# A two-layer hybrid trunk with mixture experts: gates' columns first, first-stage latents between inversion levels, and the first loads in another order

## The edit

The prompt's first two tiles and the constants are loaded first; the other tiles, the lower bounds, the two chunks and the gates' columns come behind the three weight columns, on a semaphore of their own, and TensorE's first column waits for the three columns alone. The lower bounds of layer 1 are computed at the start of the second stage. In every stage the gates' columns (unit `(6,)`) are the first token-major products, and the exponentials and the softplus that the gates need move from the start of gdn to levels; in gdn the first `gate_rows` stands before the norms. In the first stage alone the latents' squares, roots, scaling and rotation, which opened mla, stand between gdn's levels of inversion, in a buffer of the free expert slots.

```diff
@@ -83,7 +83,9 @@
-FIRST_UNITS = [4, 4]
+FIRST_UNITS = [5, 6]
+ALPHA_DONE = 2
@@ -488,9 +491,9 @@
-        TM_UNITS = [[((k,), u) for k in range(7) for u in range(2)],
-                    [unit for k in (0, 2, 4) for unit in (((k,), 0), ((k,), 1), ((k, k + 1), 2), ((k + 1,), 0), ((k + 1,), 1))]
-                    + [((6,), u) for u in range(3)]]
+        TM_UNITS = [[((k,), u) for k in (6, *range(6)) for u in range(2)],
+                    [((6,), u) for u in range(3)]
+                    + [unit for k in (0, 2, 4) for unit in (((k,), 0), ((k,), 1), ((k, k + 1), 2), ((k + 1,), 0), ((k + 1,), 1))]]
@@ -552,6 +555,9 @@
+        early_csq = span(slots, 0, 832).rearrange("p (t n) -> p t n", t=2)
+        early_rot = span(slots, 832, 128)
@@ -668,6 +674,9 @@
                 sp.dma_start(params, i.params[l:l + 1, :].to_broadcast([P, 776])).then_inc(q.params_ready, 16)
+            if l == g == 0:
+                first_chunks(sp, 0)
+                later_inputs(sp)
             e.until(20)
@@ -694,10 +703,19 @@
+        def later_inputs(sp):
+            sp.dma_start(x[:, 2:4, :], i.x_prompt[0, 2 * P:4 * P, :].rearrange("(t p) d -> p t d", p=P)).then_inc(early_c, 16)
+            for l in range(2):
+                for r in range(2):
+                    sp.dma_start(lb_rows[:, l, r:r + 1], i.hgrn_lower_bounds[l:l + 1, r * P:(r + 1) * P].rearrange("o p -> p o")).then_inc(early_c, 16)
+            sp.wait_ge(start_set, 1)
+            sp.dma_start(x[0:DEC, 4, :], i.x_sample[0]).then_inc(early_c, 16)
...
-                load_chunk(sp, early_w, l, k)
-            sp.dma_start(wba, weight_piece(i.w_in, l, IN_PIECES, 16 + len(TM_CHUNKS))).then_inc(early_w, 16)
+                load_chunk(sp, early_c, l, k)
+            sp.dma_start(wba, weight_piece(i.w_in, l, IN_PIECES, 16 + len(TM_CHUNKS))).then_inc(early_c, 16)
@@ -796,15 +814,9 @@
-            sp.dma_start(x[:, 0:4, :], i.x_prompt[0].rearrange("(t p) d -> p t d", p=P)).then_inc(start_loaded, 16)
+            sp.dma_start(x[:, 0:2, :], i.x_prompt[0, 0:2 * P, :].rearrange("(t p) d -> p t d", p=P)).then_inc(start_loaded, 16)
-            for l in range(2):
-                for r in range(2):
-                    sp.dma_start(lb_rows[:, l, r:r + 1], i.hgrn_lower_bounds[l:l + 1, r * P:(r + 1) * P].rearrange("o p -> p o")).then_inc(start_loaded, 16)
-            sp.wait_ge(start_set, 1)
-            sp.dma_start(x[0:DEC, 4, :], i.x_sample[0]).then_inc(start_loaded, 16)
-            first_chunks(sp, 0)
@@ -862,7 +874,7 @@
             pe.wait_ge(q.h_copy_a, n)
-            pe.wait_ge(early_w, 6 * 16 * (s + 1))
+            pe.wait_ge(early_w, 3 * 16 * (s + 1))
@@ -995,6 +1007,7 @@
+            pe.wait_ge(early_c, 16 * (6 + 3 * (s + 1)))
             for b in range(units_before(g, 0)):
@@ -1017,8 +1030,6 @@
             read_state(1)
-            for b in range(units_before(g, 6) + 3, units):
-                token_major(b)
             if n == 3:
@@ -1042,9 +1053,7 @@
-            pe.wait_ge(q.qk_ready, 8)
             pe.wait_ge(q.sum_read, 8)
-            pe.wait_ge(q.gates_ready, 1)
@@ -1054,6 +1063,7 @@
                 nc.tensor.matmul(ps[:, b, :], ones, ug, start=True, stop=True).then_inc(q.row_bank, 1)
+                pe.wait_ge(q.qk_ready, 8)
                 for h in range(GH):
@@ -1192,6 +1202,7 @@
             products(0)
+            pe.wait_ge(q.gates_ready, 1)
             products(1)
@@ -1649,6 +1660,13 @@
+            v.wait_ge(project.tm_read, n)
+            if g == 0:
+                v.wait_ge(project.params_ready, 16)
+            V.tensor_tensor(gg_[:, 0:n * GH].rearrange("p (t h) -> p t h", t=n), tm[:, 0:n, T_BA + 4:T_BA + 8],
+                            per_head(gdn_par[:, 4:8], n), ALU.add).then_inc(q.v_done, done.up())
+            assert done.n == ALPHA_DONE
@@ -1791,27 +1807,31 @@
-        def gdn_vector(v, l, g, e):
+        def gdn_vector(v, s, l, g, e):
...
-            ba = tm[:, 0:n, T_BA:T_BA + 8]
+            def h3(ap):
+                return ap.rearrange("p (h n) -> p h n", h=GH)
...
-            V.tensor_tensor(g3, ba[:, :, 4:8], per_head(gdn_par[:, 4:8], n), ALU.add).then_inc(q.alpha, 1)
-            v.wait_ge(q.bexp, 1)
...
-            v.wait_ge(q.soft, 1)
-            if g == 0:
-                v.wait_ge(q.nega, 1)
...
+            def gate_rows(a):
+                V.tensor_tensor(h3(ug), per_head(upto), heads(gg[:, a * GH:(a + 1) * GH]), ALU.mult).then_inc(q.ug_ready, 1)
+            v.wait_ge(q.gate_ready, 1)
+            gate_rows(0)
@@ -2012,8 +2026,33 @@
+            def latent_squares():
+                v.wait_ge(q.lat_sq, 1)
+                for k, (b, m) in enumerate(LATENT_PARTS):
+                    ins = V.tensor_reduce(ss[:, 8 + n * k:8 + n * k + n], early_csq[:, :, b:b + m], AX.X, ALU.add)
+                ins.then_inc(q.lat_sum, 1)
+            def latent_scaled():
+                v.wait_ge(q.lat_root, 1)
+                V.reciprocal(sr[:, 8:8 + 3 * n], sr[:, 8:8 + 3 * n]).then_inc(q.v_done, done.up())
+                v.wait_ge(q.v_done, done.n)
+                for k, (b, m) in enumerate(LATENT_PARTS):
+                    ins = V.tensor_tensor(early_csq[:, :, b:b + m], tm[:, 0:n, T_C + b:T_C + b + m], heads(sr[:, 8 + n * k:8 + n * k + n], m), ALU.mult)
+                ins.then_inc(q.v_done, done.up())
+            def latent_weighed():
+                v.wait_ge(q.v_done, done.n)
+                V.tensor_tensor(tm[:, 0:n, T_C:T_C + 416], early_csq, per_head(lora_gain, n), ALU.mult).then_inc(q.v_done, done.up())
+            def latent_turned():
+                v.wait_ge(q.v_done, done.n)
+                turn_latents(v, q, done, g, early_rot).then_inc(q.v_done, done.up())
...
-            gate_rows(0)
@@ -2050,6 +2089,15 @@
                 level(1, lv)
+                if s == 0:
+                    if lv == 0:
+                        latent_squares()
+                    elif lv == 1:
+                        latent_scaled()
+                    elif lv == 2:
+                        latent_weighed()
+                    elif lv == 3:
+                        latent_turned()
                 if g == 1:
@@ -2082,32 +2130,43 @@
-        def mla_vector(v, g, e):
+        LATENT_PARTS = ((0, 256), (256, 128), (384, 32))
+        def turn_latents(v, q, done, g, tmp_at):
+            n = len(HALVES[g])
+            cos, sin = (const(n_).rearrange("p (t n) -> p t n", t=NT)[:, 2 * g:2 * g + n, :] for n_ in ("cos", "sin"))
+            tmp = [tmp_at[:, k * 16 * n:(k + 1) * 16 * n].rearrange("p (t n) -> p t n", t=n) for k in range(4)]
+            kp = tm[:, 0:n, T_C + 384:T_C + 416]
+            return rope(v, q, done, (kp[:, :, 0:16], kp[:, :, 16:32]), (kp[:, :, 0:16], kp[:, :, 16:32]), cos, sin, tmp)
+        def mla_vector(v, s, g, e):
             q, done, n = mla, Count(), len(HALVES[g])
...
             tg = tm[:, 0:n, :]
             cos, sin = (const(n_).rearrange("p (t n) -> p t n", t=NT)[:, 2 * g:2 * g + n, :] for n_ in ("cos", "sin"))
+            if s == 0:
+                v.sem_inc(q.latent_ready, 1)
+            else:
+                e.until(now + 1)
+                v.wait_ge(q.csq, 1)
...
@@ -2529,27 +2588,29 @@
-            v.wait_ge(start_loaded, 7 * 16)
-            V.tensor_tensor(lb_t[:, 0:2], lb_rows[:, 1, :], lb_rows[:, 0, :], ALU.subtract).then_inc(start_set, 1)
-            v.wait_ge(start_set, 3)
-            V.scalar_tensor_tensor(lb_all[:, 1, 0:2], lb_t[:, 0:2], 0.0, lb_t[:, 2:4], ALU.min, ALU.subtract).then_inc(start_set, 1)
-            v.wait_ge(start_set, 4)
-            V.tensor_tensor(lb_all[:, 1, 2:4], lb_all[:, 1, 0:2], lb_t[:, 0:2], ALU.subtract)
-            V.tensor_scalar(lb_all[:, 1, 4:6], lb_all[:, 1, 0:2], -1.0, None, ALU.mult).then_inc(start_set, 1)
-            v.wait_ge(start_set, 5)
+            v.wait_ge(start_loaded, 2 * 16)
...
+                if s == 1:
+                    v.wait_ge(early_c, 9 * 16)
+                    V.tensor_tensor(lb_t[:, 0:2], lb_rows[:, 1, :], lb_rows[:, 0, :], ALU.subtract).then_inc(start_set, 1)
+                    v.wait_ge(start_set, 3)
+                    V.scalar_tensor_tensor(lb_all[:, 1, 0:2], lb_t[:, 0:2], 0.0, lb_t[:, 2:4], ALU.min, ALU.subtract).then_inc(start_set, 1)
+                    v.wait_ge(start_set, 4)
+                    V.tensor_tensor(lb_all[:, 1, 2:4], lb_all[:, 1, 0:2], lb_t[:, 0:2], ALU.subtract)
+                    V.tensor_scalar(lb_all[:, 1, 4:6], lb_all[:, 1, 0:2], -1.0, None, ALU.mult).then_inc(start_set, 1)
+                    v.wait_ge(start_set, 5)
...
-                gdn_vector(v, l, g, e)
+                gdn_vector(v, s, l, g, e)
...
-                mla_vector(v, g, e)
+                mla_vector(v, s, g, e)
@@ -2679,9 +2741,15 @@
+            a.wait_ge(q.v_done, ALPHA_DONE)
+            beta, gg, gt = (b[:, 0:n * GH] for b in (beta_, gg_, gt_))
+            A_.activation(gt, gg, ACT.Abs).then_inc(q.a_done, done.up())
+            a.wait_ge(q.a_done, done.n)
```

(107 more changed lines are left out.)

## The computation

```python
def trunk_layer(x, ...):
    h = rms_norm(x, p['norm_mix'])
    (a_qkv, a_z, a_beta, a_alpha, b_f, b_i, b_q, b_g, c_qa, c_kva, c_kpe) = jnp.split(h @ p['w_in'], ...)
    conv = silu(causal_conv(a_qkv, conv_buf, p['conv_w']))
    beta = jax.nn.sigmoid(a_beta)
    g = -jnp.exp(p['gdn_a_log']) * jax.nn.softplus(a_alpha + p['gdn_dt_bias'])
    o_a, new_gdn = gated_delta_chunked(aq, ak, av, g, beta, gdn_s0)
    o_a = rms_norm(o_a, p['gdn_norm']) * jax.nn.silu(a_z)
    log_f = jnp.logaddexp(jnp.log(lb), jnp.log1p(-lb) + jax.nn.log_sigmoid(b_f))   # lb of layer 0 is 0
    o_b, new_hgrn = hgrn2_chunked(silu(b_q), (1 - lb) * sigmoid(-b_f), b_i, log_f, hgrn_s0)
    qc = rms_norm(c_qa, p['mla_q_a_norm']) @ p['mla_w_q_b']
    ckv, kpe = rms_norm(c_kva, p['mla_kv_a_norm']), rope(rms_norm(c_kpe, p['mla_k_norm_rope']), pos)
    o_c = chunk_causal_attention(...)
    x = x + concat(o_a, o_b, o_c) @ p['w_out']
    return x + peer(rms_norm(x, p['norm_ffn']), ...), ...

def peer(x, w_query, sub_keys, expert_u, expert_v):
    ...                                      # top-k of product keys gives eidx and gate
    act = gelu(einsum('td,ted->te', x, expert_u[eidx]))
    return einsum('te,ted->td', gate * act, expert_v[eidx])
```

## Baseline

| | before |
|---|---|
| median of three runs | 3701.83 us |
| profiled execution | 3696.33 us |
| its span | 3694.5 us |
| PE busy | 2313.7 us (63%) |
| DVE busy | 2315.3 us (63%) |
| POOL busy | 2135.1 us (58%) |
| ACT busy | 784.2 us (21%) |
| HBM | 344 GB/s over the span |

### Profiler output for the unedited kernel

One profiled execution on the slowest core, in us unless ns is written; L12 is line 12 of the kernel. 1 busy time (PEld: TensorE's weight loads), 2 busy tenths in 40 slices (PEclk: granted clock), 3 DMA queues, 4 the chain that ended last, 5 costly groups with the idle time before them and its releaser, 6 DMA issues. The chain is left out here.

```text
span 3694.5 us, 40960 instructions
## 1 busy us (share of the span) xinstructions
PE 2313.7 (63%) x13200; PEld 1474.0 (40%) x13200; DVE 2315.3 (63%) x6515; ACT 784.2 (21%) x2109; POOL 2135.1 (58%) x2180
## 2 busy tenths in 40 slices
PE   7779478857799346656578558767799400333355
PEld 6668466635356035434245246544356100000011
DVE  3554987678714888877623798787723899444400
ACT  3322244222210423120210423222220410000000
POOL 0001354656655666667766665556656767677775
PEclk9889789878899678878689779778899755666587
DMA  4104789879999999999999999889999999999999
GB/s 169 38 19 162 295 314 356 328 293 361 347 359 409 391 348 410 390 351 408 381 408 409 406 356 399 308 312 374 364 371 409 382 354 410 409 409 404 410 409 359
DMA packets 356440, 1273.77 MB, mean 345 GB/s; under 512 B 44714, under 2 KB 51946, under 8 KB 351492
## 3 DMA queue, kind: packets, MB, share of 16 engines
q0 software_dynamic: 313344, 1140.99, 79.4%
q1 hardware_dynamic: 42884, 130.17, 9.4%
HBM read 1265.91 MB, written 4.31 MB: 344 GB/s over the span
## 5 line engine op out<-in xcount | busy, mean ns | idle before, releaser
L3120 POOL DMA_INDIRECT slots<-in_peer_expert_u,table x1010 | 991.7, 982 | 975.2 <-DVE table L2370 354.2
L3120 POOL DMA_INDIRECT slots<-in_peer_expert_v,table x1005 | 983.6, 979 | 449.7 <-issue 277.7
L1530 PE MATMUL ps<-slots,band 128*32 128x512 f32 x4020 | 717.2, 783 | 662.5 <-DMA slots<-in_peer_expert_v,table 583.7
L2497 DVE SCALAR_TENSOR_TENSOR slots<-slots,ps 128x1024 f32<-128x1024 f32 x557 | 662.6, 1217 | 154.4 <-DMA slots<-in_peer_expert_u,table 144.8
L1530 PEld LDWEIGHTS ps<-slots,band 128*32 128x32 f32 x4020 | 160.6, 129 | 1045.2 <-issue 1020.6
L2490 DVE SCALAR_TENSOR_TENSOR slots<-slots,xe 128x512 f32<-128x512 f32 x706 | 447.9, 687 | 55.4 <-DMA slots<-in_peer_expert_u,table 54.0
L901 PE MATMUL ps<-region_h,region_w 128*128 128x256 f32 (+1 forms) x1024 | 249.8, 402 | 13.5 <-DVE table L2461 13.5
L1470 PE MATMUL ps<-region_h,region_w 128*128 128x256 f32 (+1 forms) x1024 | 251.7, 399 | 0.0
L942 PE MATMUL ps<-arena,region_h 128*128 128x256 f32 (+5 forms) x1120 | 230.9, 384 | 22.6 <-ACT region_t L2659 18.8
L901 PEld LDWEIGHTS ps<-region_h,region_w 128*128 128x128 f32 x1024 | 199.9, 196 | 56.8 <-issue 13.7
L1470 PEld LDWEIGHTS ps<-region_h,region_w 128*128 128x128 f32 x1024 | 191.0, 191 | 75.7 <-issue 39.9
(11 more groups left out here) (502 smaller groups left out, 3823.3 us busy)
## 6 DMA issues: line engine op xcount, KB each, us to landing
region_w<-in_w_in SPq DMA_DIRECT2D x64, 512.0 KB, 7.1
region_w<-in_peer_w_query SPq DMA_DIRECT2D x64, 512.0 KB, 7.1
arena<-in_w_in SPq DMA_DIRECT2D x20, 1024.0 KB, 8.3
slots<-in_peer_expert_u,table POOLq DMA_INDIRECT x1010, 8.4
slots<-in_peer_expert_v,table POOLq DMA_INDIRECT x1005, 8.8
arena<-in_w_out SPq DMA_DIRECT2D x12, 1024.0 KB, 8.7
region_h<-in_w_out SPq DMA_DIRECT2D x4, 1024.0 KB, 7.8
region_v<-in_peer_sub_keys SPq DMA_DIRECT2D x8, 512.0 KB, 25.1
```

Source lines behind the costliest of these rows:

```text
L1530: mm = nc.tensor.matmul(ps[32 * j:32 * j + 32, 6 + half_, :], window(m % BAND, row), row_at((1, m), k.g)[:, half_ * 512:(half_ + 1) * 512] ...
L2497: V.scalar_tensor_tensor(rows, rows, 1.0, held, ALU.mult, ALU.mult, accum_out=own).then_inc(x_.u_free, 1)
L3120: G.indirect_dma_start(row_at(what, k.g), None, rows, bass.IndirectOffsetOnAxis(ap=numbers, axis=0)).then_inc(loaded[slot], 16)
```

## On the chip

Run time went down by 0.94%.

The changed kernel took 3664.12 us, the median of four runs (3662.38 to 3666.78), beside 3698.93 us of the kernel before (3695.13 to 3703.29): 34.8 us less, a ratio of 0.9906 with a 95% interval of 0.9893 to 0.9919. The profiled executions have spans of 3662.0 us and 3694.5 us.

The account below looks back on a forecast made before the run. No single engine bounds the kernel; expert gathers move most bytes but wait for the first stage's ids. Savings of 9 and 15 us, less 3 and 1 us, make 20 us: 3682 us, 8 times in 10 between 3666 and 3697.

Parts of the forecast that it names:

- The first stage: Work taken out before GpSimd's first gather lies on the path and moves everything behind it forward, 20 us in sum.
- First loads: Start of the first stage: half the prompt, without sample tile and lower bounds in front, saves 9 us.
- an earlier landing and a shorter chain: Start of the first stage: 4 us less landing and 3 us less of the chain on VectorE and ScalarE.
- a wait for the chunks: Start of the first stage: the first column no longer waits for the chunks, 2 us less.
- Levels: First stage's levels: the moved work costs 1 us there.
- Gate rows and latents: First stage's gdn and mla: TensorE's waits of 5.9 us and 9.8 us nearly go, 15 us; about 3 us shows between inversion levels.
- nothing in the later stages: Later stages: their gate work moves too, but dense phases run beside gathers nearly filling the DMA engines, so nothing is counted.
- The rival: Later dense phases: upset expert order costs three stages 8 us each, 24 us against 20, 3706 us; slower by over 0.2%: 0.05.

## Afterwards

### Why the prediction was right in direction and too small

**Main cause.** The time fell by 34.8 us (ratio 0.9906), and most of it comes from the gates' part, which acts in every stage: the gates' columns first, their exponentials and softplus moved from the start of gdn to levels, and no product unit left behind the levels. With this part alone the kernel took 3672.6 us beside 3700.7 us (ratio 0.9936, interval 0.9917 to 0.9955, 23.7 us). With the first loads and the first stage's latents changed and the gates as before it took 3691.4 us beside 3701.1 us (ratio 0.9977, interval 0.9961 to 0.9992, 8.5 us). The product of the two ratios is 0.9913, the whole change's is 0.9906 (interval 0.9893 to 0.9919), so the two gains add up within the noise.

**The first stage: the sum right, partly by luck.** The prediction took 20 us off the first stage, and GpSimd's wait for the first ids fell from 354.2 us to 335.0 us, 19.2 us. The terms miss by up to 5 us, and their errors cancel:

- First loads, priced at 9 us: the first column started 8.0 us earlier. Of this, 7 us were priced for an earlier landing and a shorter chain, and TensorE's first wait fell by 6.7 us (20.2 us to 13.5 us); VectorE's wait of 10.5 us for the sample tile is gone, it now waits 5.8 us for the constants. The other 2 us were priced for a wait for the chunks that the trace before does not have: its first column starts at 25.70 us, when the transposes before it (24.33 us, 1.44 us long) end.
- Levels, priced at 1 us more: from the end of the columns to the norms of gdn it became 2.4 us shorter (72.4 us to 70.0 us), and the columns themselves took 1.4 us less. This is the gates' part: alone it brings the norms 3.7 us earlier from the same first column, while first loads and latents without it leave the stretch from the first column to the norms as it was (129.3 us and 129.4 us).
- Gate rows and latents, waits of 5.9 us and 9.8 us, priced at 15 us less 3 us that would show again: the first wait is gone, the second is 3.8 us and now ends with VectorE's signal at the start of mla, not with the latents' work. These are 11.9 us of waits; from the norms of gdn to the turn of the latents the kernel needs 9.2 us less (97.8 us to 88.6 us). The latents moved alone shortened that stretch by 5.9 us, as much as their wait fell; the gates' part alone shortened it by 2.5 us only, though its wait was 5.9 us.

From the turn of the latents to the first gather 1.9 us were lost again. With the parts done apart the first gather came 10.9 us earlier (first loads and latents) and 3.9 us earlier (gates' part), 14.8 us in sum. Some of the difference goes with the clock: from the first transpose of the first stage's route to its first query column it takes 5.3 us at a clock of 1.00 before and in the whole change, but 6.2 us at 0.72 and 7.5 us at 0.63 in these two.

**Wrong: nothing in the later stages.** This step of the prediction failed: since their dense phases run beside gathers that nearly fill the DMA engines, the later stages' gate work was counted as nothing. Of the span's 32.5 us, 13.3 us came from behind the first gather. The parts done apart agree, one profiled execution each: behind the first gather the gates' part alone gained 20.4 us, the first loads and latents lost 7.3 us, which leaves 13.1 us. In the fourth stage the time from the last exponential of levels to the norms of gdn fell from 64.2 us to 54.9 us, while the DMA share in the first part of it was only 0.73 before and 0.69 after. The gathers do not run ahead of the dense phases there: POOL waits for slots that TensorE and VectorE free. These are its waits in the kernel before between 2262 and 2430 us (total, times, longest):

```profile
POOL slots L3120 <- DVE slots L2497: 14.6, 13, 3.5
POOL slots L3120 <- PE ps L1530: 14.5, 2, 12.2
POOL slots L3120 <- DVE slots L2490: 9.3, 5, 3.7
```

So a shorter dense phase there can end the kernel earlier, and a kernel that changes the order of the product units and little else shows it: its fourth stage's levels are 8.0 us shorter, and its span, 1.5 us behind at the fourth stage's first column, ends 5.4 us shorter. Over all its runs its ratio is 0.9984 (interval 0.9967 to 1.0002), so the size is not firm.

**The two parts of it.** The first is that no token-major unit (one set of columns of `w_in` for one tile of tokens) is left over behind the levels any more. Before, one unit of the two-tile stages and two of the three-tile stages were left there, on TensorE between products of the hgrn state that wait for each other. This is TensorE's timeline of the kernel before at the end of the fourth stage's levels (start, duration, line, shapes, count, idle before and what ended it):

```profile
2376.95 1.95 PE L942 MATMUL ps<-arena,region_h 128*128 128x8 f32 x16
...
2386.19 4.54 PE L942 MATMUL ps<-arena,region_h 128*128 128x8 f32 x32
2390.97 0.69 PE L973 MATMUL ps<-cst,region_w 128*128 128x128 f32 x2 [0.24 <-ACT region_t L2659]
...
2416.61 0.85 PE L1037 MATMUL ps<-arena,cst 128*128 128x288 f32 x1 [8.34 <-ACT arena L2750]
```

And the same place after the change:

```profile
2358.82 2.44 PE L954 MATMUL ps<-arena,region_h 128*128 128x160 f32 x16
2361.19 0.65 PE L1005 MATMUL ps<-state,region_w 128*64 128x128 f32 x4
2363.45 0.65 PE L1005 MATMUL ps<-state,region_w 128*64 128x128 f32 x4 [1.61 <-DVE state L1768]
2365.89 0.44 PE L985 MATMUL ps<-cst,region_w 128*128 128x128 f32 x2
...
2389.19 0.99 PE L1048 MATMUL ps<-arena,cst 128*128 128x288 f32 x3 [0.89 <-ACT arena L2815]
```

Before, the open of the last tile (2390.97 us) waits for the two units of 4.54 us and ScalarE's copy of them; after, it (2365.89 us) follows products of the expert sums without such a wait. With the gates' part alone but one or two units left behind again, the kernel took 3687.8 us beside 3701.1 us (ratio 0.9967, interval 0.9954 to 0.9979) instead of 0.9936: about half of the 24 us. With the order changed and the exponentials left at the start of gdn it is less, about 6 us, the kernel with a ratio of 0.9984.

The second part is the gates' chain that no longer opens gdn: 12 us with the units left behind (ratio 0.9967, which includes that the gates' columns come first), 18 us with none left (from 0.9984 to 0.9936). The two parts are not cleanly separate, and each has an uncertainty of some us. ScalarE's timeline at the start of the second stage's gdn, before:

```profile
755.86 1.28 ACT L2741 ACT_TABLE_LOAD   x1 [6.27 <-SPq L402]
757.15 0.21 ACT L2741 ACTIVATE small<-region_t 128x12 f32<-128x12 f32 x1
757.27 0.20 ACT L2575 ACTIVATE small<-small 128x12 f32<-128x12 f32 x1
757.50 0.21 ACT L2577 ACTIVATE small<-small 128x12 f32<-128x12 f32 x1
757.73 1.28 ACT L2579 ACT_TABLE_LOAD   x1
759.02 0.21 ACT L2579 ACTIVATE small<-small 128x12 f32<-128x12 f32 x1
759.14 1.42 ACT L2750 ACTIVATE arena<-region_c 128x288 f32<-128x288 f32 x4
760.99 0.50 ACT L2757 ACTIVATE arena<-ps,cst 128x288 f32<-128x288 f32 x1 [0.42 <-PE ps L1037]
```

And after:

```profile
739.45 1.44 ACT L2815 ACTIVATE arena<-region_c 128x288 f32<-128x288 f32 x4 [11.24 <-SPq L405]
740.91 1.28 ACT L2822 ACT_TABLE_LOAD   x1
742.20 0.50 ACT L2822 ACTIVATE arena<-ps,cst 128x288 f32<-128x288 f32 x1
```

From the meeting to the first logarithm of the norms it is 5.1 us before and 2.8 us after. Every stage has this start, and TensorE waits for it at the norms of gdn, with 8- or 12-column operations and two table loads in front (us, by stage):

| kernel | 1 | 2 | 3 | 4 | sum |
|---|---|---|---|---|---|
| before | 8.7 | 4.3 | 7.0 | 8.3 | 28.3 |
| order of the units alone | 9.0 | 4.0 | 7.7 | 4.2 | 24.9 |
| gates' part, units left behind | 5.5 | 1.0 | 4.5 | 2.9 | 13.9 |
| gates' part alone | 5.7 | 1.7 | 4.1 | 2.2 | 13.7 |
| whole change | 5.7 | 0.8 | 4.3 | 1.8 | 12.6 |

With the gates' part and units left behind these waits are 14.4 us shorter in sum and the kernel gained 12 us; with no unit left, moving the exponentials shortens them by 11.2 us and the kernel gained 18 us. The prediction read the 5.9 us wait of the first stage's gate rows and left out this wait, which opens gdn four times. Where in time the gain appears is not shown: with the gates' part alone the lead over the kernel before grows from 3.9 us at the first gather to 14.1 us at the fourth stage's first column; in the whole change it is 19.2 us at both. In the whole change's fourth stage the stretch in front of the norms is only 0.6 us shorter (19.1 us to 18.5 us), as TensorE now waits 7.3 us in it for gathered rows where it waited 4.0 us.

The Trainium skill, "ScalarE: Activation LUTs", section "What ACT_TABLE_LOAD costs", gives about 1283 ns for a table load; the trace agrees with 1.28 us. The same section adds a drain of about 1380 ns to each switch; the trace shows none, the load starts 0.02 us after the activation before it ends.

**The clock.** In the tail of the fourth stage's levels the granted clock was 0.66 before and with the gates as before, and 0.90 to 0.91 with the gates' columns first and no unit left; TensorE's busy time there went from 35.2 us to 26.3 us, with 208 and 190 products (the expert sums' among them). With units left behind and the clock at 0.89 it was 34.7 us in 42.4 us. So of the 8.7 us that this tail became shorter (45.1 us to 36.4 us), 2.7 us were there with the higher clock and two units still behind (42.4 us), and 6.0 us came when none was left; the two units behind were wide ones in that kernel and the gates' narrow ones in the kernel before, so this split is rough. The Trainium skill, "TensorE: Matmul & The Clock Gate", section "Part 1: The HAM clock gate", says that the low rate is the default and activity lifts it. These rows do not bear it out or refute it: TensorE was busy 35.2 us of 45.1 us at 0.66 and 26.3 us of 36.4 us at 0.91. With the order of the units alone the clock is 0.90 as well, so it goes with the order; why was not isolated.

**The rival.** The way to the other side, each later stage losing 8 us to an upset order of expert work, did not come: the second and third stages carried the shift of 18 us to 20 us, and the fourth added to it. With the first loads and latents changed and the gates as before, though, the profiled execution lost 7.3 us of the first stage's gain behind the first gather; over all runs 8.5 us of the 10.9 us stayed. The opposite idea, that the shift itself frees more later, is refuted as well: with the first gather 10.9 us earlier and the gates as before, the fourth stage's levels took 154.0 us, as the 153.9 us of before.

**Open.** The first loads alone brought the first column 7.7 us earlier and the kernel only 2 us (ratio 0.9994, interval 0.9980 to 1.0008); the latents alone 3 us (0.9991, interval 0.9979 to 1.0002). Neither is clear of noise. Their gains were partly given back in mla and route of the first stage, where 2.4 us of route go with the clock (0.73 where it was 1.00), and the first loads' also in the second stage. What decides where the clock falls was not found, and single runs of the kernel before spread from 3686 us to 3711 us, so terms of 2 us to 4 us that are read from one profile are not firm.

### What to carry to other kernels

A small chain that opens a phase in every stage can cost once per stage: add up its waits over all stages before calling the later ones hidden (28.3 us here, of which the first stage has 8.7 us). A DMA share of 0.93 over 300 us does not mean that a dense phase inside is free; look at the share of the very stretch (0.73 here) and at what the gathers wait for. Try small units that are left behind a serial chain ahead of it: here that was worth 6 us to 12 us, only the second clear of noise.

### What was unexpected of the hardware

- Products with few moving columns are not cheap: the 16 of a gates' unit, 8 columns wide, took 1.95 us (2376.95 us of the kernel before), the 16 of a unit 160 columns wide 2.44 us (2358.82 us of the kernel after), both at a granted clock of 1.00. The weight loads beside them took 1.86 us and 2.20 us.
- The same 45 or 46 TensorE instructions took 6.66 us of busy time at a granted clock of 1.00 and 9.22 us at 0.73. Which of the two a stretch got changed with edits far from it, also with edits that left the start of the kernel where it was.
